# A four-layer decoder trunk on one core: norms that round first, four weight tiles walked together, and 18 products of the identity behind each norm's statistics

## The chip, the cores and the metric

The kernel runs on one core of one Trainium2 chip. The metric is the device time of one execution in microseconds (us), and lower is better. TensorE (PE), VectorE (DVE), ScalarE (ACT), GpSimd (POOL) and the DMA queues run side by side, each in the order of its own program, and wait for one another on semaphores.

## The reference, cut to what matters

One inference step of four layers runs over 512 prompt tokens and 8 sample tokens, 520 columns in all, with 1024 features. Layer i has a token mixer (0 and 3: HGRN2, a gated linear recurrence; 1: sparse attention with an indexer; 2: an S5 state space) and an MLP with a squared ReLU of 4096 hidden features. Each of the eight sublayers ends in a post-norm:

```python
xp = layer_norm(DN_ALPHA * xp + mixer(xp), ln_mix_g[i], ln_mix_b[i])
xp = layer_norm(DN_ALPHA * xp + sq_relu_mlp(xp, mlp_w1[i], mlp_w2[i]), ln_ffn_g[i], ln_ffn_b[i])
```

All arithmetic is float32. So a sublayer's first products with its weights need the norm of the sublayer before.

## The kernel before, in words

Activations stand with features on the 128 partitions: `x` is 8 blocks (k, or m) of 128 x 520. A weight chunk n is 128 output features by 1024 inputs, 512 KB, and a tile T is its product with all 520 columns, accumulated over 8 blocks k into two PSUM banks of `lp`. To keep float32 precision a factor is split into a rounded part and a rest: weights into `wh` (rounded, by ACT, `high`) and `wl` (the rest, by POOL or, in the HGRN layers, DVE, `low`), activations into `xh` (ACT) and `xl` (POOL, `split`). A tile is three products for each block and each half of the columns, `wh*xh`, `wh*xl` and `wl*xh` (lines 1515 to 1517), so 48 products.

Every engine's order is written out by hand. SP streams the 389 chunks into `raw`, which holds 2 (`RAW`). `wh` and `wl` hold 4 chunks (`SPL`), and `high` and `low` are issued `AHEAD = 3` chunks ahead of the tile that TensorE works on. A chunk's `high` waits until the chunk four before it has been used (`chunk_done`). PE waits on `low_count(n)` before it uses chunk n.

At the end of a sublayer `residual` adds a finished tile to `r`, ACT squares it, and DVE and POOL sum rows and squares. PE turns these sums into mean and mean square over the features in the banks of `mb` (`stats`, line 1544). Then comes the norm: on DVE (`norm`) the mean is copied, squared and taken from the mean square (lines 1072 to 1074), ACT takes logarithm and exponential for the reciprocal deviation (554, 555), and then for each of 8 blocks m DVE subtracts the mean (1080) and multiplies (1083) into one of two rows of `lw`, ACT applies gain and shift into `x` (559) and rounds it into `xh` (563), and POOL takes the rest into `xl` (398).

What stands behind this in the programs is what the change touches. POOL's order around an MLP's first norm is

```python
for m in range(KT):
    low_at(tail + m + AHEAD)          # the last one is chunk cm + 2
    square_sum(ln, m)
split(x, 8 * (3 * y["i"] + 2))        # eight blocks
...  low(i * 4 + (c0 + c + AHEAD), ...)   # the first one is chunk cm + 3
```

with cm the MLP's first chunk. ACT's order is the same: `high` of chunk cm + 2, `finish_norm`, then in `hidden(0)` `high` of chunk cm + 3. In the attention layer ACT issues eight small loads and POOL then `low` of the layer's fourth chunk; in an HGRN layer DVE makes it, behind a load and a conversion of the masks (1113, 1120).

On PE a sublayer starts with `pair`: two tiles walked together block by block, as `xl` becomes ready, and then the others one after the other (`tile`). `copy_out`, `copy_tile` and `hidden` on ACT empty the banks; PE starts tile T when `tile_out` says that the tiles up to T - 2 are out.

Of the kernel before, what the change touches and what calls it, by code (L numbers as in the profile page):

```python
# [20 lines left out]
ALU = mybir.AluOpType  # L21
ACT = mybir.ActivationFunctionType
# [83 lines left out]
def trunk(nc, I, O, kinds=KINDS):  # L106
# [134 lines left out]
    sum_ready, stats_ready, var_ready, rstd_ready = sem("sum_ready"), sem("stats_ready"), sem("var_ready"), sem("rstd_ready")  # L241
    norm_ready, x_ready, xh_ready, xl_ready = sem("norm_ready"), sem("x_ready"), sem("xh_ready"), sem("xl_ready")
    x_loaded = [sem(f"x_loaded{i}") for i in range(4)]
# [97 lines left out]
    def low_count(n):  # L341
# [4 lines left out]
        return w_low, n - before + 1  # L346

    block = ctx.enter_context(nc.Block())

# [32 lines left out]
    def _(pool):  # L382
# [10 lines left out]

        def split(src, n0, ms=range(KT)):

            for m in ms:
                pool.wait_ge(xh_ready, n0 + m + 1)
                pool.tensor_tensor(xl[:, m, :], src[:, m, :], xh[:, m, :].bitcast(F32), ALU.subtract  # L398
                                   ).then_inc(xl_ready, 1)
# [28 lines left out]
        for y in plan:  # L428
# [60 lines left out]
            else:  # L489

                clear_sums(ln)
                for m in range(KT):
                    low_at(tail + m + AHEAD)
                    square_sum(ln, m)
            split(x, 8 * (3 * y["i"] + 2))

# [16 lines left out]
            if y["i"] < L - 1:  # L513
                split(x, 8 * (3 * y["i"] + 3))


    @block.scalar
    def _(act):
# [31 lines left out]
        def finish_norm(ln, y, last):  # L550

            act.preload_act_table_set("natural_log_exp_and_others")
            act.wait_ge(var_ready, ln + 1)
            link.step(act.activation(rstd, rstd, ACT.Ln, bias=eps[:, 0:1]))  # L554
            act.activation(rstd, rstd, ACT.Exp, scale=-0.5).then_inc(rstd_ready, 1)
            kind = 2 * (ln % 2)
            for m in range(KT):
                act.wait_ge(norm_ready, 8 * ln + m + 1)
                act.activation(x[:, m, :], lw[:, 6 + m % 2, :], ACT.Identity, scale=lnp[:, kind, y["i"], m:m + 1],  # L559
                               bias=lnp[:, kind + 1, y["i"], m:m + 1]).then_inc(x_ready, 1)  # L560
                if not last:
                    act.wait_ge(x_ready, 8 * ln + m + 1)
                    act.activation(xh[:, m, :], x[:, m, :], ACT.Copy).then_inc(xh_ready, 1)

# [19 lines left out]
        for y in plan:  # L584
            ln = 2 * y["i"]
            c0, t0 = y["c"], y["t"]
            if y["kind"] == 0:
# [14 lines left out]
                def copy_out(h, j):  # L602

                    p, T = h % 2, t0 + 4 * h + j
                    src = lp[:, 2 * (T % 2):2 * (T % 2) + 2, 0:NH2]
                    act.wait_ge(chunk_done, c0 + 4 * h + j + 1)
# [92 lines left out]
            if y["kind"] == 1:  # L699
# [4 lines left out]
                def copy_tile(c, dst, **kw):  # L704
                    act.wait_ge(chunk_done, c0 + c + 1)
                    T = t0 + c
                    act.activation(halves(dst), lp[:, 2 * (T % 2):2 * (T % 2) + 2, 0:NH2], ACT.Copy, **kw
                                   ).then_inc(tile_out, 1)
# [17 lines left out]
                for c in range(1, 5):  # L726
                    high_at(c0 + c + AHEAD)
                    copy_tile(c, qi[:, c - 1, :])
                    if c == 1:

                        act.wait_ge(ki_var, 1)
                        link.step(act.activation(lw[:, 5, :], lw[:, 5, :], ACT.Ln, bias=eps[:, 0:1]))
                        act.activation(lw[:, 5, :], lw[:, 5, :], ACT.Exp, scale=-0.5).then_inc(ki_rstd, 1)
                        act.wait_ge(ki_norm, 1)
                        act.wait_ge(b_loaded, 16 * 8)
                        act.activation(kiT, kiT, ACT.Identity, scale=kiln[:, 0:1], bias=kiln[:, 1:2]).then_inc(ki_ready, 1)
                        act.wait_ge(ki_ready, 1)
                        act.dma_start(O["kidxT"], kiT[0:IDX_DIM, :]).then_inc(kv_stored, 16)
# [247 lines left out]
            for half in range(2):  # L986
                c1, t1 = y["cm"] + 32 * half, y["tm"] + 24 * half
                g1 = HHALF * (2 * y["i"] + half)
                act.wait_ge(tile_out, t1)

                def hidden(i):
                    for c in range(4):
# [4 lines left out]
                        if g1 or not isinstance(i, int) or c >= 2:  # L997
                            act.wait_ge(h_ready, i * 4 + (g1 + c - 1))
                        act.activation(halves(lw[:, 6 + c % 2, :]), lp[:, 2 * (T % 2):2 * (T % 2) + 2, 0:NH2], ACT.Relu  # L999
                                       ).then_inc(tile_out, 1)  # L1000

                hidden(0)
                with act.Fori(1, HHALF // 4) as i:
# [23 lines left out]
    def _(dve):  # L1027
# [41 lines left out]
        def norm(ln, y):  # L1069

            dve.wait_ge(stats_ready, ln + 1)
            link.step(dve.tensor_copy(halves(mean), mb[:, 0:2, 0:NH2]))
            link.step(dve.tensor_tensor(lw[:, 6, :], mean, mean, ALU.mult))
            dve.tensor_tensor(halves(rstd), mb[:, 2:4, 0:NH2], halves(lw[:, 6, :]), ALU.subtract).then_inc(var_ready, 1)
            for m in range(KT):
                if m == 0:
                    dve.wait_ge(var_ready, ln + 1)
                else:
                    dve.wait_ge(x_ready, 8 * ln + m - 1)
                link.step(dve.tensor_tensor(lw[:, 6 + m % 2, :], r[:, m, :], mean, ALU.subtract))  # L1080
# [418 lines left out]
    def _(pe):  # L1499
# [26 lines left out]
        def part(n, T, ks, split=None):  # L1526
# [4 lines left out]
            if KT - 1 in ks:  # L1531
                ins.then_inc(chunk_done, 1)

        def pair(n, T, split, ks=range(KT)):

            for k in ks:
                part(n, T, (k,), split)
                part(n + 1, T + 1, (k,), split)

        def stats(ln, ready, n):  # L1540
# [77 lines left out]
        def dsa(y, c0, t0):  # L1618
            pair(c0, t0, 8 * 3 * y["i"])

            pe.wait_ge(ki_raw, 1)
            pe.wait_ge(b_loaded, 16 * 8)
            for b in range(2):
# [3 lines left out]
            ins.then_inc(ki_stats, 1)  # L1627
            for c in range(2, 5):
                tile(c0 + c, t0 + c)

# [176 lines left out]
        for y in plan:  # L1807
            ln = 2 * y["i"]
            c0, t0 = y["c"], y["t"]
            if y["kind"] == 0:  # L1810
                g0 = 8 * y["j"]
                for h in range(HEADS + 1):
# [102 lines left out]
            for half in range(2):  # L1915
                c1, t1 = y["cm"] + 32 * half, y["tm"] + 24 * half
                s0_ = 0
                if half == 0:

                    pair(c1, t1, 8 * (3 * y["i"] + 2))  # L1920
                    s0_ = 1
# [154 lines left out]
```

## Time and profile before

| what | value |
|---|---|
| median of 3 runs | 3243.29 us (3243.13 to 3245.08) |
| the profiled execution | 3235.7 us |
| its span, first to last instruction | 3233.9 us |
| TensorE busy with products | 2885.5 us, 89% of the span |
| VectorE, ScalarE, GpSimd busy | 46%, 33%, 32% |
| mean granted TensorE clock, of full speed | 0.923 |
| HBM traffic over the span | 82 GB/s |

All durations that follow come from the profiled execution, which took 7.6 us less than the median of the runs. A busy share is a mean over stages; what a change in one stage is worth is read from that stage.

### The profile page before, as it was taken

Reading aid. Unit: us, or ns where it says so; the run is one execution under the profiler, and the core shown is the slowest. Engines: PE = TensorE matmul, PEld = TensorE weight load, DVE = VectorE, ACT = ScalarE, POOL = GpSimd, SP = SyncE. Lnnn points to the kernel's source line nnn. Section 1 sums busy time; section 2 is a strip of 40 time slices with the busy share of each in tenths; the row PEclk is TensorE's granted clock in tenths of the full one; section 3 lists DMA queues with packets and bytes.
Section 4 is the critical chain, followed back from the end, with each engine's and each line's share of the span. In section 5 each row is a group of like instructions: output and inputs, shape, how many; then the busy total and the mean of one; then the engine's idle time right before and its main releaser. Section 6 shows DMA issues by size and latency. Waiting matters only on the chain. (4 is left out here: it accounts for less than half of the span.)

```text
span 3233.9 us, 54787 instructions
## 1 busy us (share of the span) xinstructions
PE 2885.5 (89%) x22296; PEld 2787.9 (86%) x22296; DVE 1479.6 (46%) x2170; ACT 1051.1 (33%) x1612; POOL 1042.7 (32%) x548
## 2 busy tenths in 40 slices
PE   7999789999899998999943777999989998899997
PEld 7999789999769998999942677999989997799997
DVE  4555363251327425506249844713425554461442
ACT  4554432222331434212241223312235554331222
POOL 2000453445523126344430025534440001453442
PEclk9999899999897979999976579999999998899999
DMA  4222122222334322222231012222223221122221
GB/s 138 81 81 80 55 72 85 91 84 85 104 84 164 123 69 78 85 91 91 85 95 23 23 50 79 85 85 91 85 72 100 90 81 56 60 86 83 91 85 65
DMA packets 118301, 267.52 MB, mean 83 GB/s; under 512 B 10274, under 2 KB 57890, under 8 KB 118018
## 3 DMA queue, kind: packets, MB, share of 16 engines
q1 hardware_dynamic: 56592, 206.10, 19.2%
q10 hardware_dynamic: 56434, 41.41, 4.8%
q0 software_dynamic: 5120, 17.83, 1.5%
q8 instruction: 110, 1.80, 0.2%
q14 instruction: 45, 0.37, 0.0%
HBM read 242.24 MB, written 23.07 MB: 82 GB/s over the span
## 5 line engine op out<-in xcount | busy, mean ns | idle before, releaser
L1515 PE MATMUL lp<-xh,wh 128*128 128x260 f32 x4176 | 1225.3, 293 | 129.3 <-POOL xl L398 118.8
L1517 PE MATMUL lp<-xh,wl 128*128 128x260 f32 x4176 | 1202.2, 288 | 0.0
L1516 PE MATMUL lp<-xl,wh 128*128 128x260 f32 x4176 | 1200.6, 287 | 0.0
L388 POOL TENSOR_TENSOR wl<-raw,wh 128x1024 fp32r<-128x1024 f32 x325 | 800.8, 2465 | 934.0 <-ACT wh L525 612.7
L1515 PEld LDWEIGHTS lp<-xh,wh 128*128 128x128 f32 x4176 | 812.3, 195 | 158.3 <-issue 121.8
L1516 PEld LDWEIGHTS lp<-xl,wh 128*128 128x128 f32 x4176 | 811.5, 194 | 0.5
L1517 PEld LDWEIGHTS lp<-xh,wl 128*128 128x128 f32 x4176 | 810.3, 194 | 0.0
L1515 PE MATMUL lp<-hh,wh 128*128 128x260 f32 x2048 | 588.3, 287 | 40.9 <-DVE hl L1489 40.9
L1517 PE MATMUL lp<-hh,wl 128*128 128x260 f32 x2048 | 586.4, 286 | 0.0
L1516 PE MATMUL lp<-hl,wh 128*128 128x260 f32 x2048 | 584.7, 285 | 0.0
L1515 PEld LDWEIGHTS lp<-hh,wh 128*128 128x128 f32 x2048 | 394.3, 193 | 42.5 <-POOL wl L388 42.5
L1516 PEld LDWEIGHTS lp<-hl,wh 128*128 128x128 f32 x2048 | 394.0, 192 | 0.0
L1517 PEld LDWEIGHTS lp<-hh,wl 128*128 128x128 f32 x2048 | 393.5, 192 | 0.0
L1489 DVE TENSOR_TENSOR hl<-lw,hh 128x520 f32 x128 | 313.5, 2449 | 15.8
L525 ACT ACTIVATE wh<-raw 128x1024 fp32r<-128x1024 f32 x192 | 202.7, 1056 | 343.8 <-PE lp L1517 309.1
L533 ACT ACTIVATE wh<-raw 128x1024 fp32r<-128x1024 f32 x197 | 207.6, 1054 | 227.6 <-PE lp L1517 135.9
L1046 DVE SCALAR_TENSOR_TENSOR r<-x,lp 128x520 f32<-128x520 f32 x56 | 39.0, 696 | 460.9 <-PE lp L1517 460.8
L999 ACT ACTIVATE lw<-lp 128x520 f32<-128x520 f32 x128 | 77.5, 605 | 492.1 <-PE lp L1517 492.1
L398 POOL TENSOR_TENSOR xl<-mixA,xh 128x520 fp32r<-128x520 f32 x16 | 20.7, 1322 | 670.1 <-ACT xh L539 670.1
L1487 DVE TENSOR_TENSOR lw<-lw 128x520 f32<-128x520 f32 x128 | 99.7, 779 | 218.3 <-ACT lw L999 216.9
L1044 DVE TENSOR_TENSOR r<-r,lp 128x520 f32<-128x520 f32 x32 | 22.3, 696 | 339.7 <-PE lp L1517 339.7
L406 POOL TENSOR_TENSOR lw<-lw 128x520 f32<-128x520 f32 x56 | 75.3, 1345 | 180.3 <-ACT lw L548 180.3
(327 smaller groups left out, 2970.8 us busy)
## 6 DMA issues: line engine op xcount, KB each, us to landing
raw<-in_wstream SPq DMA_DIRECT2D x389, 512.0 KB, 3.5
s<-in_s_in ACTq DMA_DIRECT2D x16, 512.0 KB, 5.7
out_hg_s<-s ACTq DMA_DIRECT2D x16, 512.0 KB, 3.3
pg<-in_kpages POOLq DMA_DIRECT2D x16, 512.0 KB, 5.1
pg<-in_vpages POOLq DMA_DIRECT2D x16, 512.0 KB, 5.6
bias_rows<-bsm ACTq DMA_DIRECT2D x1, 2560.0 KB
x<-in_xT ACTq DMA_DIRECT2D x4, 520.0 KB, 7.6
out_kT<-r ACTq DMA_DIRECT2D x1, 2080.0 KB, 6.7
```

What stands on the lines that cost most here:

```text
L388: pool.tensor_tensor(wl[:, s, :], raw[:, r_, :], wh[:, s, :].bitcast(F32), ALU.subtract).then_inc(w_low, 1)
L406: pool.tensor_tensor(rsq, rsq, lw[:, 2 + m % 2, :], ALU.add).then_inc(sq_added, 1)
L525: act.activation(wh[:, s, :], raw[:, r_, :], ACT.Copy).then_inc(w_high, 1)
L533: act.activation(wh[:, n % SPL, :], raw[:, n % RAW, :], ACT.Copy).then_inc(w_high, 1)
L999: act.activation(halves(lw[:, 6 + c % 2, :]), lp[:, 2 * (T % 2):2 * (T % 2) + 2, 0:NH2], ACT.Relu).then_inc(tile_out, 1)
L1044: dve.tensor_tensor(halves(r[:, m, :]), halves(r[:, m, :]), src, ALU.add).then_inc(tile_out, 1)
L1046: dve.scalar_tensor_tensor(halves(r[:, m, :]), halves(x[:, m, :]), ALPHA, src, ALU.mult, ALU.add).then_inc(tile_out, 1)
L1487: link.step(dve.tensor_tensor(hq, lw[:, 6 + c % 2, :], lw[:, 6 + c % 2, :], ALU.mult))
L1489: dve.tensor_tensor(lo, hq, hi.bitcast(F32), ALU.subtract).then_inc(h_ready, 1)
L1515: pe.matmul(bank(T, half), wh[:, slot, w], hi[:, k0 + k, t], start=first, stop=False)
L1516: pe.matmul(bank(T, half), wh[:, slot, w], lo[:, k0 + k, t], start=False, stop=False)
L1517: ins = pe.matmul(bank(T, half), wl[:, slot, w], hi[:, k0 + k, t], start=False, stop=last)
```

## The change

In the norm ACT squares the mean out of PSUM and DVE takes it from the mean square; the mean is copied behind that. DVE multiplies by gain and reciprocal deviation in one instruction and uses four rows of `lw` where there were two. ACT makes `xh` first, straight from the row, and then `x`; POOL's `split` waits for both.

On PE `pair` is rebuilt on `lead`: for a block k the products with `xh` of all tiles come first (`wh*xh`, `wl*xh`), and the product with `xl` of block k - 1 behind them. `four` walks four tiles so, blocks 0 to 5 together and 6 and 7 tile by tile, with tiles 2 and 3 in the banks of `mb`; it takes the place of `pair` and two `tile` at the start of the HGRN layers, of the attention layer and of each MLP. In the attention layer the fifth tile then comes ahead of the statistics of the indexer keys. Behind the statistics of each norm but the last PE forms 18 products of the identity with itself, 128 columns of float32, which nothing reads.

```diff
@@ gpsimd
-        def split(src, n0, ms=range(KT)):
+        def split(src, n0, ms=range(KT), made=None):
             for m in ms:
                 pool.wait_ge(xh_ready, n0 + m + 1)
+                if made is not None:
+                    pool.wait_ge(x_ready, made + m + 1)
...
-            split(x, 8 * (3 * y["i"] + 2))
+            split(x, 8 * (3 * y["i"] + 2), made=8 * ln)
@@ scalar, finish_norm
+            act.wait_ge(stats_ready, ln + 1)
+            act.activation(halves(lw[:, 6, :]), mb[:, 0:2, 0:NH2], ACT.Square).then_inc(msq_ready, 1)
             act.wait_ge(var_ready, ln + 1)
...
-                act.activation(x[:, m, :], lw[:, 6 + m % 2, :], ACT.Identity, scale=lnp[:, kind, y["i"], m:m + 1],
-                               bias=lnp[:, kind + 1, y["i"], m:m + 1]).then_inc(x_ready, 1)
+                row, shift = lw[:, NORM_ROWS[m % 4], :], lnp[:, kind + 1, y["i"], m:m + 1]
                 if not last:
-                    act.wait_ge(x_ready, 8 * ln + m + 1)
-                    act.activation(xh[:, m, :], x[:, m, :], ACT.Copy).then_inc(xh_ready, 1)
+                    act.activation(xh[:, m, :], row, ACT.Identity, bias=shift).then_inc(xh_ready, 1)
+                act.activation(x[:, m, :], row, ACT.Identity, bias=shift).then_inc(x_ready, 1)
@@ scalar, attention layer
-                    if c == 1:
+                    if c == 4:
                         act.wait_ge(ki_var, 1)
@@ vector, norm
+            dve.wait_ge(msq_ready, ln + 1)
+            dve.tensor_tensor(halves(rstd), mb[:, 2:4, 0:NH2], halves(lw[:, 6, :]), ALU.subtract).then_inc(var_ready, 1)
             link.step(dve.tensor_copy(halves(mean), mb[:, 0:2, 0:NH2]))
-            link.step(dve.tensor_tensor(lw[:, 6, :], mean, mean, ALU.mult))
-            dve.tensor_tensor(halves(rstd), mb[:, 2:4, 0:NH2], halves(lw[:, 6, :]), ALU.subtract).then_inc(var_ready, 1)
...
-                    dve.wait_ge(x_ready, 8 * ln + m - 1)
+                if m >= 4:
+                    dve.wait_ge(x_ready, 8 * ln + m - 3)
...
-                dve.tensor_tensor(lw[:, 6 + m % 2, :], lw[:, 6 + m % 2, :], rstd, ALU.mult).then_inc(norm_ready, 1)
+                dve.scalar_tensor_tensor(row, row, gain, rstd, ALU.mult, ALU.mult).then_inc(norm_ready, 1)
@@ tensor
+        def lead(tiles, split, ks):
+            ks = list(ks)
+            for at, k in enumerate(ks + [None]):
+                if k is not None:
+                    pe.wait_ge(xh_ready, split + k + 1)
+                    for n, T, in_mb in tiles:
+                        if k == 0:
+                            pe.wait_ge(*low_count(n))
+                            if T >= 2 and not in_mb:
+                                pe.wait_ge(tile_out, T - 1)
+                        piece(n, T, k, False, in_mb, False)
+                if at:
+                    pe.wait_ge(xl_ready, split + ks[at - 1] + 1)
+                    for n, T, in_mb in tiles:
+                        ins = piece(n, T, ks[at - 1], True, in_mb, True)
+                        if ks[at - 1] == KT - 1:
+                            ins.then_inc(chunk_done, 1)
+
+        def four(n, T, split):
+            tiles = [(n + a, T + a, a >= 2) for a in range(4)]
+            lead(tiles, split, range(KT - 2))
+            for one in tiles:
+                lead([one], split, range(KT - 2, KT))
@@ tensor, stats
+            if ln < 2 * L - 1:
+                for _ in range(18):
+                    pe.matmul(lp[:, 0, 0:P], ident[:], ident[:], start=True, stop=True)
@@ tensor, attention layer
-            pair(c0, t0, 8 * 3 * y["i"])
+            four(c0, t0, 8 * 3 * y["i"])
+            tile(c0 + 4, t0 + 4)
             pe.wait_ge(ki_raw, 1)
+            pe.wait_ge(tile_out, t0 + 4)
...
-            for c in range(2, 5):
-                tile(c0 + c, t0 + c)
             pe.wait_ge(ki_var, 1)
@@ tensor, HGRN layer
-                        pair(c0, t0, 8 * 3 * y["i"])
-                        for j in range(2, 4):
-                            tile(c0 + j, t0 + j)
+                        four(c0, t0, 8 * 3 * y["i"])
@@ tensor, MLP
-                    pair(c1, t1, 8 * (3 * y["i"] + 2))
+                    four(c1, t1, 8 * (3 * y["i"] + 2))
...
-                    for c in range(2, 4):
-                        tile(c1 + c, t1 + c)
```

## Rows read from the trace of the kernel before

**Rows 1.** The page, part 1: busy us (share of the span) xinstructions.
```profile
PE 2885.5 (89%) x22296; PEld 2787.9 (86%) x22296; DVE 1479.6 (46%) x2170; ACT 1051.1 (33%) x1612; POOL 1042.7 (32%) x548
```

**Rows 2.** Waits of TensorE: us in total, times, longest.
```profile
PE lp L1515 <- POOL xl L398: 118.8, 21, 19.0
...
PE lp L1515 <- DVE hl L1489: 40.9, 8, 5.1
...
PE mb L1655 <- ACT lw L717: 4.3, 1, 4.3
```

**Rows 3.** Timeline of PE around the last MLP's norm: start, us, engine.
```profile
2814.87 1.04 PE L1544 MATMUL mb<-lw,ones_mean 128*128 128x260 f32 x4
2823.66 0.56 PE L1515 MATMUL lp<-xh,wh 128*128 128x260 f32 x1 [7.75 <-POOL xl L398]
```

**Rows 4.** Timeline of DVE in that norm.
```profile
2816.01 0.70 DVE L1072 COPY lw<-mb 128x520 f32<-128x520 f32 x1 [2.88 <-PE mb L1544]
...
2817.48 0.70 DVE L1074 TENSOR_TENSOR lw<-mb,lw 128x520 f32<-128x520 f32 x1
...
2819.71 0.70 DVE L1083 TENSOR_TENSOR lw<-lw 128x520 f32<-128x520 f32 x1 [0.80 <-ACT lw L555]
...
2822.41 1.67 DVE L1083 TENSOR_TENSOR lw<-lw 128x520 f32<-128x520 f32 x1
```

**Rows 5.** Timeline of ACT in that norm and behind it.
```profile
2818.22 0.73 ACT L554 ACTIVATE lw<-lw,eps 128x520 f32<-128x520 f32 x1 [3.11 <-DVE lw L1074]
2818.98 0.64 ACT L555 ACTIVATE lw<-lw 128x520 f32<-128x520 f32 x1
...
2837.49 1.04 ACT L525 ACTIVATE wh<-raw 128x1024 fp32r<-128x1024 f32 x1
...
2852.55 0.60 ACT L999 ACTIVATE lw<-lp 128x520 f32<-128x520 f32 x1 [3.70 <-PE lp L1517]
```

**Rows 6.** Timeline of POOL before, in and behind that norm.
```profile
2809.48 2.40 POOL L388 TENSOR_TENSOR wl<-raw,wh 128x1024 fp32r<-128x1024 f32 x1
2822.02 3.21 POOL L398 TENSOR_TENSOR xl<-x,xh 128x520 fp32r<-128x520 f32 x2 [10.14 <-ACT xh L563]
...
2836.28 2.70 POOL L398 TENSOR_TENSOR xl<-x,xh 128x520 fp32r<-128x520 f32 x2 [2.16 <-ACT xh L563]
2838.93 2.40 POOL L388 TENSOR_TENSOR wl<-raw,wh 128x1024 fp32r<-128x1024 f32 x1
```

**Rows 7.** Stretches: each engine busy us (instructions), PEclk, DMA share, GB/s.
```profile
2823.66:2829.60 5.94, 5.94 (x27) 5.94 (x28) 5.84 (x7) 3.46 (x5) 3.32 (x3) 0.50 0.00 0
...
2852.50:2921.00 68.50, 68.50 (x576) 68.50 (x575) 46.92 (x38) 18.75 (x24) 30.49 (x12) 1.00 0.28 92
...
1259.80:1262.80 3.00, 3.00 (x14) 3.00 (x15) 2.96 (x3) 1.46 (x2) 2.56 (x2) 0.50 0.00 0
```

**Rows 8.** Timeline of DVE, norm and start of the last HGRN layer.
```profile
2407.94 0.70 DVE L1072 COPY lw<-mb 128x520 f32<-128x520 f32 x1 [2.88 <-PE mb L1544]
...
2434.72 2.36 DVE L1120 TENSOR_TENSOR wl<-raw,wh 128x1024 fp32r<-128x1024 f32 x2
```

**Rows 9.** Timeline of ACT there: the copy of the fourth tile.
```profile
2446.15 0.60 ACT L620 ACTIVATE lw<-lp 128x520 f32<-128x520 f32 x1 [3.46 <-PE lp L1517]
```

**Rows 10.** Timeline of DVE at the start of the first layer.
```profile
30.05 1.22 DVE L1120 TENSOR_TENSOR wl<-raw,wh 128x1024 fp32r<-128x1024 f32 x1
```

**Rows 11.** Timeline of ACT there: the copy of the fourth tile.
```profile
45.20 0.60 ACT L620 ACTIVATE lw<-lp 128x520 f32<-128x520 f32 x1 [4.19 <-PE lp L1517]
```

**Rows 12.** Timeline of DVE, norm ahead of the attention layer.
```profile
816.58 0.70 DVE L1072 COPY lw<-mb 128x520 f32<-128x520 f32 x1 [2.88 <-PE mb L1544]
```

**Rows 13.** Timeline of POOL at the start of the attention layer.
```profile
843.53 2.35 POOL L388 TENSOR_TENSOR wl<-raw,wh 128x1024 fp32r<-128x1024 f32 x1 [4.01 <-ACT wh L533]
```

**Rows 14.** Timeline of PE there: first product of the indexer weights.
```profile
863.68 7.18 PE L1635 MATMUL mb<-bsm,x 128*128 128x8 f32 x48
```

**Rows 15.** Chain that ended last, TensorE on 128 fp32 columns: start, us.
```profile
2749.73 0.89 PE mb L1575 x8
```

More of the change, by code:

```diff
@@ L241, in trunk @@
     sum_ready, stats_ready, var_ready, rstd_ready = sem("sum_ready"), sem("stats_ready"), sem("var_ready"), sem("rstd_ready")
-    norm_ready, x_ready, xh_ready, xl_ready = sem("norm_ready"), sem("x_ready"), sem("xh_ready"), sem("xl_ready")
+    msq_ready, norm_ready, x_ready, xh_ready, xl_ready = sem("msq_ready"), sem("norm_ready"), sem("x_ready"), sem("xh_ready"), sem("xl_ready")
     x_loaded = [sem(f"x_loaded{i}") for i in range(4)]
@@ L346, in low_count, with out_banks @@
         return w_low, n - before + 1
+    def out_banks(T, in_mb=False):
+        return (mb if in_mb else lp)[:, 2 * (T % 2):2 * (T % 2) + 2, 0:NH2]
+    NORM_ROWS = (6, 7, 2, 3)
     block = ctx.enter_context(nc.Block())
@@ L513, in _ @@
             if y["i"] < L - 1:
-                split(x, 8 * (3 * y["i"] + 3))
+                split(x, 8 * (3 * y["i"] + 3), made=8 * (ln + 1))
     @block.scalar
@@ L604, in copy_out @@
                     p, T = h % 2, t0 + 4 * h + j
-                    src = lp[:, 2 * (T % 2):2 * (T % 2) + 2, 0:NH2]
+                    src = out_banks(T, h == 0 and j >= 2)
                     act.wait_ge(chunk_done, c0 + 4 * h + j + 1)
@@ L706, in copy_tile @@
                     T = t0 + c
-                    act.activation(halves(dst), lp[:, 2 * (T % 2):2 * (T % 2) + 2, 0:NH2], ACT.Copy, **kw
+                    act.activation(halves(dst), out_banks(T, 2 <= c < 4), ACT.Copy, **kw
                                    ).then_inc(tile_out, 1)
@@ L989, in _ @@
                 act.wait_ge(tile_out, t1)
+                first = 0
                 def hidden(i):
@@ L998, in hidden @@
                             act.wait_ge(h_ready, i * 4 + (g1 + c - 1))
-                        act.activation(halves(lw[:, 6 + c % 2, :]), lp[:, 2 * (T % 2):2 * (T % 2) + 2, 0:NH2], ACT.Relu
+                        act.activation(halves(lw[:, 6 + c % 2, :]), out_banks(T, half == 0 and i is first and c >= 2), ACT.Relu
                                        ).then_inc(tile_out, 1)
-                hidden(0)
+                hidden(first)
                 with act.Fori(1, HHALF // 4) as i:
@@ L1071, in norm @@
             dve.wait_ge(stats_ready, ln + 1)
+            dve.wait_ge(msq_ready, ln + 1)
+            dve.tensor_tensor(halves(rstd), mb[:, 2:4, 0:NH2], halves(lw[:, 6, :]), ALU.subtract).then_inc(var_ready, 1)
             link.step(dve.tensor_copy(halves(mean), mb[:, 0:2, 0:NH2]))
-            link.step(dve.tensor_tensor(lw[:, 6, :], mean, mean, ALU.mult))
-            dve.tensor_tensor(halves(rstd), mb[:, 2:4, 0:NH2], halves(lw[:, 6, :]), ALU.subtract).then_inc(var_ready, 1)
             for m in range(KT):
+                row, gain = lw[:, NORM_ROWS[m % 4], :], lnp[:, 2 * (ln % 2), y["i"], m:m + 1]
                 if m == 0:
                     dve.wait_ge(var_ready, ln + 1)
-                else:
-                    dve.wait_ge(x_ready, 8 * ln + m - 1)
-                link.step(dve.tensor_tensor(lw[:, 6 + m % 2, :], r[:, m, :], mean, ALU.subtract))
+                if m >= 4:
+                    dve.wait_ge(x_ready, 8 * ln + m - 3)
+                link.step(dve.tensor_tensor(row, r[:, m, :], mean, ALU.subtract))
                 if m == 0:
                     dve.wait_ge(rstd_ready, ln + 1)
-                dve.tensor_tensor(lw[:, 6 + m % 2, :], lw[:, 6 + m % 2, :], rstd, ALU.mult).then_inc(norm_ready, 1)
+                dve.scalar_tensor_tensor(row, row, gain, rstd, ALU.mult, ALU.mult).then_inc(norm_ready, 1)
         dve.wait_ge(consts_set, 7)
@@ L1532, in part, with piece @@
                 ins.then_inc(chunk_done, 1)
-        def pair(n, T, split, ks=range(KT)):
-            for k in ks:
-                part(n, T, (k,), split)
-                part(n + 1, T + 1, (k,), split)
+        def piece(n, T, k, low_, in_mb, last):
+            w, slot = slice(k * P, (k + 1) * P), n % SPL
+            for half in range(2):
+                t, out = slice(half * NH2, (half + 1) * NH2), out_banks(T, in_mb)[:, half, :]
+                if low_:
+                    ins = pe.matmul(out, wh[:, slot, w], xl[:, k, t], start=False, stop=last and k == KT - 1)
+                else:
+                    pe.matmul(out, wh[:, slot, w], xh[:, k, t], start=k == 0, stop=False)
+                    ins = pe.matmul(out, wl[:, slot, w], xh[:, k, t], start=False, stop=False)
+            return ins
+        def lead(tiles, split, ks):
[15 more added lines that the diff above has]
+                            ins.then_inc(chunk_done, 1)
+        def pair(n, T, split, ks=range(KT)):
+            lead([(n, T, False), (n + 1, T + 1, False)], split, ks)
+        def four(n, T, split):
[3 more added lines that the diff above has]
+                lead([one], split, range(KT - 2, KT))
         def stats(ln, ready, n):
@@ L1916, in _ @@
                 c1, t1 = y["cm"] + 32 * half, y["tm"] + 24 * half
-                s0_ = 0
                 if half == 0:
-                    pair(c1, t1, 8 * (3 * y["i"] + 2))
-                    s0_ = 1
+                    four(c1, t1, 8 * (3 * y["i"] + 2))
                 g1 = HHALF * (2 * y["i"] + half)
                 if half == 0:
-                    for c in range(2, 4):
-                        tile(c1 + c, t1 + c)
                     lo_, hi_ = 1, HHALF // 4
```

## The prediction, made before the change was run

> **What bounds the kernel now.** I began with the page: TensorE is busy for 89% of the span [rows 1], so a change counts by what it does to the stretches in which TensorE stands. The list of TensorE's waits names them: the first products of a sublayer (line 1515) waited 118.8 us, in 21 waits, for POOL's `xl` [rows 2]. The largest share lies behind the norms. Six of the eight are followed at once by products (the one ahead of the S5 layer and the last are not).
>
> The timelines of the four engines in the last MLP's norm show one of the six; I count from the end of the statistics on PE, 2814.87 + 1.04 = 2815.91, and the first product comes at 2823.66, 7.75 us later [rows 3]. On DVE three steps run from 2816.01 to 2818.18, ACT's logarithm and exponential follow, and the first multiplication starts at 2819.71, or at 3.80 [rows 4, 5]. From there DVE and POOL take turns: a DVE instruction of 0.70 us takes 1.67 when a `split` is running [rows 4]. The eighth `split` ends at 2838.98 [rows 6]: 19.27 us for DVE's sixteen less one instructions and POOL's eight.
>
> What the reader should see next is which work is queued behind the norm. POOL's last `low` ahead of it starts at 2809.48 (chunk cm + 2), and the next one, of chunk cm + 3, only at 2838.93 behind the eighth `split`; it ends at 2841.33, or at 25.42 [rows 6]. ACT's `high` for it stands behind ACT's part of the norm too, at 2837.49 [rows 5]. Before, this hurts nobody. Only the fourth tile needs chunk cm + 3, and it is over at 2852.5 [rows 5], so with 48 products at the steady pace (576 products in 68.50 us [rows 7], 0.119 each, 5.7 a tile) it began at 2846.8, 5.5 us after its weights were there. So the four tiles are over at 36.6.
>
> The clock matters as well: behind the gap TensorE ran at 0.50 of its speed, the 1.2 GHz level, for 27 products in 5.94 us; behind another norm for 14 in 3.00 [rows 7].
>
> **The change, part by part.** *The statistics.* Two of DVE's three steps leave the path; ACT's square comes in, 0.64 like the exponential [rows 5]. The sum is 0.10 + 0.64 + DVE 0.74 + 0.76 + 0.64 and a handover of 0.07: 2.95 in place of 3.80, so 0.85 is saved. With a square of 0.73, like the logarithm, it is 0.76. The mean's copy and the first subtraction lie beside the logarithm and the exponential, as long as they are.
>
> *The eight blocks.* DVE keeps 16 instructions on two SBUF operands, POOL its 8, and they still take turns, so I leave the 19.27. Rounding first brings `xh` forward by one ACT instruction, but `split` now waits for `x`, which is as late as `xh` was. Four rows let DVE run ahead of ACT, not of POOL; I allow 1 us either way. Queued behind POOL's waits is still `low` of chunk cm + 3. It ends at 25.42 - 0.85 = 24.57.
>
> *Four tiles.* At block 0 `lead` waits for `low_count` of each of its tiles, the fourth included. The first `xh` is there at about 2.95 + 0.70 + 0.73 = 4.4. PE does the products of block 0 with `xh` for three tiles (2 halves, 2 products: 12) and then waits for chunk cm + 3 until 24.57. Everything else that it could do stands behind that wait, the other blocks of the three ready tiles too. That nothing passes a waiting product is what the trace shows at line 1655, where PE stood 4.3 us for ACT [rows 2] with products of the next tile behind it.
>
> The Trainium skill says the same in "TensorE: Matmul & The Clock Gate", Part 2: only weight loads are pulled ahead, products stay in program order. By that rule the sum is the one worked out here; were products free to pass, it would be that of the first rival below.
>
> After the wait 180 products are left: 180 x 0.119 = 21.4. The clock will be low again after so long a gap: 27 products in 5.94 cost 2.7 more than at full speed, 14 in 3.00 cost 1.3 [rows 7]; I take 2.0. The four end at 24.57 + 21.4 + 2.0 = 48.0 where they ended at 36.6: 11.4 lost.
>
> The Trainium skill (the same page, Part 1) says that idle TensorE falls back to the low level and steady work lifts it. By it the 18 products buy nothing here, since a much longer gap follows them; did they carry the clock over it, 2.0 at each of seven places, 14 us, would come off the sum.
>
> *What follows the four.* The tiles now end 12 products, 1.4 us, apart. The fifth tile waits until three are copied out, and ACT's third copy waits until DVE has squared and split the first. That one is out 4.3 us ahead of the end; ACT takes 0.6, DVE three steps of 0.7 when alone, but POOL's `low` of 2.40 [rows 6] can come between two of them twice, and the third copy takes 0.6: late by nothing to 3.8. I take 2.0, so 13.4 for an MLP and 53.6 for four.
>
> *The last HGRN layer.* The statistics end 0.10 before 2407.94. DVE's `low` of the fourth chunk, behind the masks, ends at 2434.72 + 1.18, at 28.06 [rows 8]; the fourth tile was over at 2446.15, at 38.3 [rows 9]. Now: 28.06 - 0.85 + 21.4 + 2.0, and 0.6 for a copy that the fifth tile waits for: 51.2, or 12.9 lost. *The first layer* has no norm ahead of it: 30.05 + 1.22 = 31.27 [rows 10], + 21.4 + 2.0 + 0.6 = 55.3, against 45.2 [rows 11]: 10.1.
>
> *The attention layer.* Statistics end at 816.48 [rows 12], `low` of the fourth chunk at 845.88, at 29.40 [rows 13], and the indexer's weights (line 1635) came at 863.68, at 47.2 [rows 14]. Now the four end at 29.40 - 0.85 + 21.4 + 2.0 = 52.0; the fifth chunk's parts (copy 0.60, square 0.64, `high` 1.04, `low` 2.40 from 4.3 before the end) cost 0.4; the fifth tile 5.7; the key statistics, twice the 4 pieces of [rows 3], 1.9; and PE then waits for three DVE steps, 2.2 [rows 4], which lay under tiles before. So 62.2: 15.0 lost. ACT's chain for the keys and the store of `kidxT` move behind that and lie beside the indexer's products, 7.18 [rows 14]. POOL's page loads keep their place behind the fourth chunk.
>
> *Gains elsewhere.* The S5 layer's norm and the last give 0.85 each. Where `pair` stays (two places at the end of each HGRN layer, the attention output, the S5 output) eight products with `xh`, 1.0 us or more, run while POOL makes `xl`, 1.35 [rows 6]: 1.0 each, 6.0 in all, between 0 and 8. *The 18 products* cost nothing: 36 pieces of 0.111 [rows 15], 4.0 us, end ahead of the first `xh`; if `xh` came earlier, each us of the rest would be on the path.
>
> **The sum.** 53.6 + 12.9 + 10.1 + 15.0 - 1.7 - 6.0 = 83.9 us. The profiled execution of 3235.7 becomes 3319.6; the median of the runs is 7.6 above it, so 3243.3 + 83.9 = 3327. With the bounds of the clock, of what follows the four and of the gains it lies between +69 and +102: 3312 to 3345.
>
> **Rivals.** *The four run as they read* (faster). If chunk cm + 3 were there when PE comes to it, 192 products from 4.4 on end at 27.2: 9.4 gained at each MLP, 11.1 at the last HGRN layer, 37.0 against 47.2 in the attention layer; with the other gains 66.6 us, 3177. It decides at 13.2 after the statistics (36.6 - 21.4 - 2.0): a `low` earlier than that makes the change a gain, a later one a loss. For it: POOL stands idle for 10.14 us ahead of the first `split` [rows 6], and the slot is free once the tile before is done. Against it: the order of POOL's and ACT's programs, which [rows 5, 6] show and the diff leaves alone. Chance 0.08.
>
> *The delay is taken up later.* If DVE or the weight stream paced what follows, half of it could vanish: +42, 3285. For it: the second product of each MLP half waits 5.1 us for `hl`, 40.9 us in all [rows 2]. Against it: that wait hangs on the last hidden tile and moves along, and behind the four TensorE is busy without a break, 68.50 of 68.50 us [rows 7]. Chance 0.06.
>
> *The change does nothing on balance*, if the `low` came near 13: chance 0.02, within 6 us of 3243.
>
> **Chances and range.** The forecast has 0.84. A measurement of this kernel can tell about 0.2%, 6.5 us, from no change. Faster 0.08, within 0.2% 0.02, slower 0.90. The range reaches from the case of the half that vanishes to a little above the upper bound: 3284 to 3350.
>
> **What the profile will show.** Right: after the 18 products and 12 products at line `piece`, one wait of PE for `wl` of some 18 us behind each of six norms, and 13 us or so in the first layer; the first DVE multiplication 2.95 after the statistics; the granted clock at 0.50 behind the wait; the fourth tile over at 48; in the attention layer a wait of PE for DVE ahead of the indexer's weights. Wrong: no wait for `wl`, or one that ends before 13; a gap between tiles after the four far above 3.8; DVE and POOL taking much less than 19 us for the eight blocks.

## The result, and the profile after

The changed kernel takes 3342.32 us, the median of 4 runs (3331.96 to 3345.84), against 3244.18 for the kernel before (4 runs, 3243.13 to 3258.04): a ratio of 1.0287 with the interval 1.0251 to 1.0323, so slower by 2.9%. The forecast was 3327, with a range of 3284 to 3350. The profiled execution took 3343.43 us, 107.7 more than the one of before, where the sum of the prediction had 83.9. Two executions of the runs further down are left out of the ratios, one of e3's ten (3768.12 us) and one of the 28 of the kernel before that ran beside e1 to e4 (4847.1 us), whose granted clock over the whole span was 0.711 and 0.628.

Part 1 of the page of the changed kernel answers to [rows 1]:

```profile
PE 2918.1 (87%) x22548; PEld 2823.5 (84%) x22548; DVE 1469.7 (44%) x2162; ACT 1051.6 (31%) x1620; POOL 1048.4 (31%) x548
```

TensorE is busy 32.6 us more (the 7 x 18 added products and time at the low clock), in a span 107.7 us longer: most of what was lost is TensorE standing still. The list of its waits says for what (us in total, times, longest), beside [rows 2]:

```profile
PE mb L1554 <- POOL wl L394: 94.7, 5, 21.6
...
PE lp L1527 <- DVE hl L1501: 41.2, 8, 5.3
PE mb L1554 <- DVE wl L1132: 32.6, 2, 20.3
PE lp L1554 <- ACT xh L547: 31.7, 5, 12.2
...
PE lp L1554 <- ACT xh L586: 15.9, 1, 15.9
...
PE lp L1527 <- ACT lw L1010: 5.1, 4, 1.3
```

The 21 waits for `xl` are no longer the first line. In their place stand 51.0 us for `xh` (lines 547, 586 and 571, 31.7, 15.9 and 3.4) and seven waits for `wl`, 127.3 us: six behind norms, and one at the start of the first layer. All are at a product into `mb`: at the fourth tile, behind the 12 products of block 0 of the other three. The wait for `hl` is what it was.

TensorE around the last MLP's norm, to be held against [rows 3]:

```profile
2911.76 1.04 PE L1592 MATMUL mb<-lw,ones_mean 128*128 128x260 f32 x4
2912.64 4.18 PE L1606 MATMUL lp<-ident 128*128 128x128 f32 x36
2917.40 0.39 PE L1554 MATMUL lp<-xh,wh 128*128 128x260 f32 x1 [0.58 <-ACT xh L571]
...
2937.37 0.58 PE L1554 MATMUL mb<-xh,wh 128*128 128x260 f32 x1 [18.28 <-POOL wl L394]
...
2961.85 0.38 PE L1527 MATMUL lp<-xh,wh 128*128 128x260 f32 x1 [1.27 <-ACT lw L1010]
```

The statistics end at 2912.80. The identity products follow, then 12 products of three tiles, the first 4.60 us after the statistics where it was 7.75 [rows 3]. Then TensorE stands for 18.28 us. The last row is the first product of the fifth tile: the four were over 1.27 us before it, at 2960.58, or 47.8 us after the statistics. POOL and DVE there, beside [rows 4, 6]:

```profile
2906.37 2.40 POOL L394 TENSOR_TENSOR wl<-raw,wh 128x1024 fp32r<-128x1024 f32 x1
2918.11 3.34 POOL L406 TENSOR_TENSOR xl<-x,xh 128x520 fp32r<-128x520 f32 x2 [9.34 <-ACT x L572]
...
2934.97 2.34 POOL L394 TENSOR_TENSOR wl<-raw,wh 128x1024 fp32r<-128x1024 f32 x1
```

```profile
2915.82 0.76 DVE L1095 SCALAR_TENSOR_TENSOR lw<-lw,lnp 128x520 f32<-128x520 f32 x1 [0.21 <-ACT lw L565]
```

The reader should see that POOL is idle for 9.34 us ahead of the first `split`, and makes the `wl` that TensorE waits for only behind the eighth. It is ready at 2937.31, 24.51 us after the statistics. The stretches behind the wait (PE, PEld, DVE, ACT, POOL busy, granted clock, DMA) show the clock at 0.50 first and at 1.00 from about 2940.5 on:

```profile
2937.40:2939.00 1.60, 1.60 (x7) 1.60 (x8) 0.00 (x0) 0.00 (x0) 0.00 (x0) 0.50 0.41 69
...
2940.50:2941.50 1.00, 1.00 (x11) 1.00 (x10) 0.00 (x0) 0.00 (x0) 0.00 (x0) 1.00 0.00 0
```

The starts of the attention layer and of the last HGRN layer (PE's timeline):

```profile
870.45 0.59 PE L1554 MATMUL mb<-xh,wh 128*128 128x260 f32 x1 [21.58 <-POOL wl L394]
...
906.31 10.41 PE L1686 MATMUL mb<-bsm,x 128*128 128x8 f32 x48 [2.58 <-DVE lw L1213]
...
2507.27 0.58 PE L1554 MATMUL mb<-xh,wh 128*128 128x260 f32 x1 [20.30 <-DVE wl L1132]
```

To see where the rest is, I cut both spans at the end of each norm's statistics. The table has the difference to the profiled execution of before, in us, for the change and for the experiments that follow (four MLPs in one column):

| kernel | first layer | MLPs | attention | S5 | last HGRN | sum |
|---|---|---|---|---|---|---|
| predicted | +8.1 | +53.6 | +14.0 | -1.9 | +10.9 | +84.7 |
| the change | +14.9 | +48.6 | +17.8 | +2.9 | +24.0 | +108.2 |
| e1: `wl` early | +11.0 | -22.2 | -8.1 | +2.7 | -2.9 | -19.4 |
| e2: two together | -1.5 | -12.3 | +4.3 | +2.1 | +10.1 | +2.7 |
| e3: three together | -0.1 | -18.2 | -1.7 | +2.7 | +4.8 | -12.6 |
| e4: e1, no identity products | +12.3 | -14.3 | -8.0 | -1.1 | -1.5 | -12.6 |
| e5: norm alone | +0.4 | -8.5 | +2.9 | +2.5 | +10.8 | +8.2 |
| e6: identity products alone | +4.8 | +0.5 | +3.5 | -1.7 | +4.3 | +11.4 |
| e7: e2, attention as before | -1.6 | -13.3 | -5.3 | +1.5 | +1.2 | -17.5 |
| e8: placed by readiness | +7.4 | -27.5 | -1.5 | +2.2 | -7.1 | -26.6 |
| e9: e8, attention as e1 | +2.3 | -26.2 | -7.9 | +2.5 | -5.4 | -34.6 |

The predicted row is the prediction's sum laid out by stage; the last norm's 0.85 lies behind the last cut. These are single executions. The MLP column repeats best: e8 and e9 have the same MLPs and differ by 1.3 us in the four, though by 2.5 in the one behind the S5 layer. The HGRN columns do not repeat: e8 and e9 have the same first layer and differ by 5.1 us in it. Why is told at the end. Verdicts on a whole kernel therefore go by the medians, and verdicts on a part by its stage.

### The profile page after: what moved, and what is told of

Its sections match the earlier page's. It is cut to its first block and busy times, and to the rows that moved or that the text cites. A ratio compares the mean times of both kernels' runs of the same rounds, so it can differ in the third digit from the quotient of the medians.

```text
span 3341.6 us, 55340 instructions
## 1 busy us (share of the span) xinstructions
PE 2918.1 (87%) x22548; PEld 2823.5 (84%) x22548; DVE 1469.7 (44%) x2162; ACT 1051.6 (31%) x1620; POOL 1048.4 (31%) x548
## 5 line engine op out<-in xcount | busy, mean ns | idle before, releaser
L1527 PE MATMUL lp<-xh,wh 128*128 128x260 f32 x3600 | 1049.1, 291 | 14.8 <-POOL wl L394 5.2
L1529 PE MATMUL lp<-xh,wl 128*128 128x260 f32 x3600 | 1031.3, 286 | 0.0
L1528 PE MATMUL lp<-xl,wh 128*128 128x260 f32 x3600 | 1029.2, 286 | 0.0
L1527 PEld LDWEIGHTS lp<-xh,wh 128*128 128x128 f32 x3600 | 694.1, 193 | 36.6 <-issue 25.9
L1528 PEld LDWEIGHTS lp<-xl,wh 128*128 128x128 f32 x3600 | 693.5, 193 | 0.4
L1529 PEld LDWEIGHTS lp<-xh,wl 128*128 128x128 f32 x3600 | 692.6, 192 | 0.0
L1501 DVE TENSOR_TENSOR hl<-lw,hh 128x520 f32 x128 | 289.7, 2263 | 15.8
L1499 DVE TENSOR_TENSOR lw<-lw 128x520 f32<-128x520 f32 x128 | 118.5, 926 | 277.6 <-ACT lw L1010 272.6
L1554 PE MATMUL mb<-xh,wh 128*128 128x260 f32 x224 | 63.3, 309 | 127.3 <-POOL wl L394 94.7
```

The lines of the kernel that those rows point to most:

```text
L1499: link.step(dve.tensor_tensor(hq, lw[:, 6 + c % 2, :], lw[:, 6 + c % 2, :], ALU.mult))
L1501: dve.tensor_tensor(lo, hq, hi.bitcast(F32), ALU.subtract).then_inc(h_ready, 1)
L1527: pe.matmul(bank(T, half), wh[:, slot, w], hi[:, k0 + k, t], start=first, stop=False)
L1528: pe.matmul(bank(T, half), wh[:, slot, w], lo[:, k0 + k, t], start=False, stop=False)
L1529: ins = pe.matmul(bank(T, half), wl[:, slot, w], hi[:, k0 + k, t], start=False, stop=last)
L1554: pe.matmul(out, wh[:, slot, w], xh[:, k, t], start=k == 0, stop=False)
```

## The experiments

My theory: the loss is one order, `high` and `low` of the fourth chunk behind the whole norm, and every other part of the change is worth something or nothing. The rival: the new walk or the new norm is itself slow, and the wait for `wl` only shows it. Each experiment has 4 to 10 runs. Ratios are to runs of the kernel before on the same chip, with medians of 3243.49 (e1 to e4), 3246.4 (e5 to e8) and 3246.63 us (e9). No experiment differs from the kernel before by 2%; what is called a gain has an interval that ends below 1.

**e1: the fourth chunk's weights ahead of the norm.** The walk and the norm stay as in the change, ACT's `high` and POOL's `low` move to where POOL stood idle:

```diff
@@ gpsimd
+            low_at(y["cm"] + AHEAD)
             split(x, 8 * (3 * y["i"] + 2), made=8 * ln)
@@ scalar
+            high_at(y["cm"] + AHEAD)
...
             finish_norm(ln, y, False)
```

The same ahead of the attention layer and the last HGRN layer (there by POOL instead of DVE), each taken out at its old place. The first layer has no norm and stays.

> The changed kernel, with the fourth chunk's rounding (ACT) and rest (POOL) moved ahead of the norm at every place with four tiles but the first layer's start. Order theory (the four wait because the rest of the fourth chunk is queued behind the norm): TensorE's 18 us waits for wl vanish, four tiles are over some 27 us after the statistics instead of 47.8, about 20 us less at each of six places, 3190 to 3220 us. Rival (walking four tiles, the mb banks or the denser start cost the time by themselves): 3300 or more.

Measured: 3222.84 us, ratio 0.9929 (0.99 to 0.9958), 119.5 us under the change's median, and a little above the expected range. TensorE and POOL in the last MLP's norm:

```profile
2803.05 4.18 PE L1615 MATMUL lp<-ident 128*128 128x128 f32 x36
2807.92 0.39 PE L1563 MATMUL lp<-xh,wh 128*128 128x260 f32 x1 [0.70 <-ACT xh L576]
...
2832.53 0.38 PE L1536 MATMUL lp<-xh,wh 128*128 128x260 f32 x1 [1.33 <-ACT lw L1017]
```

```profile
2802.13 2.35 POOL L394 TENSOR_TENSOR wl<-raw,wh 128x1024 fp32r<-128x1024 f32 x1 [2.95 <-ACT wh L546]
2808.63 3.38 POOL L406 TENSOR_TENSOR xl<-x,xh 128x520 fp32r<-128x520 f32 x2 [4.16 <-ACT x L577]
```

The `low` lies under the statistics and is done at 2804.48, 1.27 us after their end at 2803.21. No wait for `wl` is left in the four tiles. They are over at 2831.20, 28.0 us after the statistics (the prediction's first rival had 27.2 for this case; the change 47.8, before 36.6). The order is the cause: moving it alone takes 119 us off. What kept e1 above its range: the first layer's own wait of 12.33 us, which this edit leaves, and the norm behind the S5 layer, where `high` waited 5.34 us for its chunk's transfer and pushed the norm back, so that this MLP gained 0.6 and the others 6.6 to 8.3.

**e2 and e3: fewer tiles together, the weights' order as in the change.** The first two tiles walk all blocks together and the others follow one by one (e2); or three walk blocks 0 to 5 together, and the fourth tile follows alone (e3). The edit of e2:

```diff
-            lead(tiles, split, range(KT - 2))
-            for one in tiles:
-                lead([one], split, range(KT - 2, KT))
+            lead(tiles[:2], split, range(KT))
+            for one in tiles[2:]:
+                lead([one], split, range(KT))
```

> The changed kernel, with two tiles walked together and the third and fourth alone behind them (still in the mb banks); the norm, the 18 products and the attention layer's order stay. Order theory: no wait for the fourth chunk, since it is there when its tile comes; the norm's 0.85 us and the earlier starts remain as gains, 3210 to 3235 us. Rival (norm, identity products or the attention layer's order cost the time): above 3243 us.

> The changed kernel, with three tiles walked together, whose chunks are there, and the fourth alone behind them. Order theory: three tiles are over at about 24 and the fourth at about 30 us after the statistics (36.6 before), 3195 to 3220 us. Rival (walking tiles together costs the time): between e2 and the changed kernel, above 3260 us.

Measured: e2 3235.49 us, 0.998 (0.9956 to 1.0004), just above its range and not to be told from before; e3 3224.64 us, 0.994 (0.9915 to 0.9965), likewise above its range. With the late `low` left where it is, not asking for it early is enough to lose nothing, and three tiles, whose weights are all there, gain 3.7 to 5.7 us at each MLP. In the last one e3's three tiles were over at 27.3 and the fourth at 33.1 us after the statistics, where 24 and 30 were expected. TensorE's waits for `xh` in e2:

```profile
PE lp L1554 <- ACT xh L571: 32.0, 36, 1.7
```

Two tiles have too few products to fill the time until the next block: 36 short waits, 32.0 us. Three tiles fill more of it, with 18 such waits and 13.4 us in e3, and four fill it: in the change there are 6, 3.4 us, one ahead of each walk.

**e4: e1 without the 18 products.** One edit, the three lines in `stats` taken out.

> As e1_early, without the 18 products of the identity. If these hold the clock over the gap, the first products behind each of six norms run at half clock for 14 to 27 products again: 8 to 16 us more than e1_early. If they buy nothing: within 3 us of e1_early.

Measured: 3233.7 us, 0.9961 (0.9941 to 0.9982), 10.9 more than e1, inside what was expected; the intervals of the two ratios overlap, so the size is rough. TensorE's list of waits shows 32.4 us in 6 waits for the first `xh` where e1 has 8.3, which is only the products' own time. What is lost is behind it. The stretches from the statistics on, of e4 and then of e1:

```profile
2807.80:2811.70 3.90, 0.03 (x1) 0.00 (x0) 2.74 (x5) 2.13 (x4) 1.29 (x1) 0.83 0.31 91
2811.70:2816.50 4.80, 3.97 (x18) 3.97 (x19) 4.73 (x6) 3.73 (x6) 3.25 (x2) 0.50 0.09 35
2816.50:2822.00 5.50, 5.50 (x45) 5.50 (x45) 5.39 (x6) 3.04 (x5) 3.04 (x3) 0.94 0.01 3
```

```profile
2807.00:2808.20 1.20, 0.50 (x5) 0.31 (x4) 1.17 (x3) 1.06 (x2) 0.00 (x0) 1.00 0.52 212
2808.20:2831.20 23.00, 22.99 (x192) 22.78 (x191) 17.82 (x16) 12.75 (x19) 14.74 (x10) 1.00 0.00 1
```

After 4.71 us without a product the clock is at 0.50, the 1.2 GHz level, and 18 products take 4.0 us. In e1, with 0.70 us, it stays at 1.00 and 192 products take 23.0 us. That is 2.1 to 2.9 us at three MLPs (stages of 395.6 against 393.4 in the last) and 0.7 at the one behind the S5 layer.

**e5, e6 and e7: one part of the change alone.** e5 has the norm and nothing of the walk; e6 has only the 18 products; e7 is e2 with the attention layer's start as before (two tiles together, key statistics, three tiles):

```diff
-            four(c0, t0, 8 * 3 * y["i"])
-            tile(c0 + 4, t0 + 4)
+            pair(c0, t0, 8 * 3 * y["i"])
...
             ins.then_inc(ki_stats, 1)
+            for c in range(2, 5):
+                tile(c0 + c, t0 + c)
```

> The kernel before with the new norm alone (square on ACT, four rows, rounded part first, split waiting for both); pair, tiles and the attention layer's order as before. The prediction's term: 0.85 us at each of eight norms, some 3236 us. Rival (the norm's new order delays POOL's split): 3243 us or more.

> The kernel before with the 18 products of the identity alone. They fill 4.2 of the 7.75 us gap. If the clock stays up over the remaining 3.5 us, the first products run at full speed, but pair is then fed by xl, so nothing or at most 2 us a norm: 3231 to 3244 us. Rival (the products delay something): above 3247 us.

> As e2_two, with the attention layer's start as in the kernel before (two tiles, key statistics, three tiles). If the moved key statistics cost PE a wait for DVE and the chain behind it, the stage from the statistics of the first MLP to those of the attention layer falls from 439.9 to some 434 us and the time by 4 to 6 us. Rival: the same as e2_two, and the stage is longer for another reason.

Measured: e5 3250.92 us, 1.0005 (0.9984 to 1.0026), no gain where one was expected. e6 3248.14 us, 1.0013 (0.9993 to 1.0033), none either. Both times lie in the ranges of the rivals, but the kernel before took 3246.4 us on that chip, and the rows below show neither delay. e7 3223.78 us, 0.9937 (0.9917 to 0.9957), some 12 under e2, which ran on another chip, where 4 to 6 were expected.

In e5 the last MLP's norm is faster as the prediction had it, 7.08 us to the first product in place of 7.75:

```profile
2833.63 0.56 PE L1521 MATMUL lp<-xh,wh 128*128 128x260 f32 x1 [7.08 <-POOL xl L402]
```

and three of the MLP stages are 2.5 to 2.8 us shorter. That is more than the 0.67 us of the gap, and it is the clock: in the last MLP's stage TensorE idles 20.3 us where it idled 19.8, and its same products take 377.4 us in place of 380.3, at a mean clock of 0.98 against 0.97. The last HGRN stage of that execution is 10.8 us longer, with the same products, and the medians show no gain. In e6 the products stand in a gap that they do not fill (timeline, then stretches):

```profile
2827.15 4.18 PE L1558 MATMUL lp<-ident 128*128 128x128 f32 x36
2835.07 0.56 PE L1515 MATMUL lp<-xh,wh 128*128 128x260 f32 x1 [3.74 <-POOL xl L398]
```

```profile
2831.50:2835.10 3.60, 0.03 (x1) 0.06 (x1) 3.53 (x5) 2.80 (x4) 1.67 (x2) 0.88 0.00 0
2835.10:2841.00 5.90, 5.90 (x27) 5.90 (x28) 5.80 (x7) 3.46 (x5) 3.29 (x3) 0.50 0.00 0
```

The first product still waits for `xl`, 3.74 us behind them, and finds the clock at 0.50. The 18 products pay only together with the walk that puts `xh` first and so begins 0.6 or 0.7 us behind them. e7's attention stage is 9.6 us shorter than e2's, which prices the new order of that layer when two tiles walk together. Another 8.9 us between these two profiles lie in the last HGRN layer, which the edit doesn't touch.

**e8 and e9: each start by what is ready there.** e8 is e1 with two tiles together in the first layer, three in the S5 layer's MLP (its fourth chunk back at the old place), and the key statistics ahead of the fifth tile. e9 puts the fifth tile back ahead of them:

```diff
@@ e8 against e1
-                        four(c0, t0, 8 * 3 * y["i"])
+                        four(c0, t0, 8 * 3 * y["i"], 4 if y["i"] else 2)
...
-                    four(c1, t1, 8 * (3 * y["i"] + 2))
+                    four(c1, t1, 8 * (3 * y["i"] + 2), 3 if y["kind"] == 2 else 4)
@@ e9 against e8
             four(c0, t0, 8 * 3 * y["i"])
+            tile(c0 + 4, t0 + 4)
...
             ins.then_inc(ki_stats, 1)
-            tile(c0 + 4, t0 + 4)
```

> As e1_early, with two tiles together at the start of the first layer (its fourth chunk can't be early), three in the S5 layer's MLP with the fourth chunk's rounding left behind the norm, and the key statistics of the attention layer ahead of the fifth tile. Order theory: 11 us come back in the first layer, 3 in that MLP, 2 in the attention layer: 3203 to 3212 us, faster than every kernel so far. Rival: within 3 us of e1_early.

> The kernel of the run with everything placed by when its weights are ready (e8), with one block of the attention layer back in the change's order: the fifth tile ahead of the statistics of the indexer keys. In e8 TensorE stood 8.32 us (845.15 to 853.47) ahead of these statistics, because the fourth tile's copy, which frees their banks, stands on ACT behind a high that waited 5.95 us for its weight DMA; the stage from norm to norm took 434.1 us, against 427.5 in e1, where the fifth tile fills that time. Theory (the fifth tile first hides the copy's wait): the attention stage falls back to 426.5 to 429 us, no wait of over 3 us there, and the whole comes to 3197 to 3207, some 6 under e8. Rival (the stream of the weights is what is late, and the order only moves the wait): the stage stays above 432 and the time at 3204 to 3213.

Measured: e8 3207.25 us, 0.9881 (0.9845 to 0.9917), in its range. Its MLP behind the S5 layer went from 0.6 to 6.1 us gained, but its attention stage lost most of e1's gain. PE's and ACT's timelines of e8 say why:

```profile
853.47 2.07 PE L1686 MATMUL mb<-lw,ones_idx 128*128 128x260 f32 x4 [8.32 <-issue]
```

```profile
851.82 1.06 ACT L547 ACTIVATE wh<-raw 128x1024 fp32r<-128x1024 f32 x1 [5.95 <-DMA raw<-in_wstream]
852.78 0.58 ACT L723 ACTIVATE qi<-mb 128x520 f32<-128x520 f32 x1
```

The statistics go into the banks that the fourth tile leaves; its copy stands on ACT behind a `high` that waits 5.95 us for its chunk. The fifth tile fills that time. e9 measured 3205.29 us, 0.9863 (0.9832 to 0.9895). Its attention stage is 427.7 us against 434.1, inside the theory's 426.5 to 429, and the largest wait at its start is 2.30 us:

```profile
848.51 1.11 PE L1687 MATMUL mb<-lw,ones_idx 128*128 128x260 f32 x4 [0.96 <-issue]
...
852.81 1.45 PE L1696 MATMUL mb<-bsm,x 128*128 128x8 f32 x6 [2.30 <-DVE lw L1224]
```

A wait of 4.25 us for ACT further on (line 1716) stands in the kernel before too, with 4.32 (line 1655), so "no wait of over 3 us" holds for the start only. The time lies in the ranges of the theory and of the rival, and by the medians, from two chips, e9 and e8 can't be told apart; by the stage the order is worth 6.4 us. e9 has the lowest median of the study, 1.4% under the kernel before and 137 us under the change.

## Why the prediction was right, step by step

The mechanism came as forecast, a wait for the fourth chunk's `wl` behind each of six norms and in the first layer. That the time landed in the range owes something to luck: the 107.7 us between the two profiles are above the upper bound of 102 that the sum gave itself, the 98.1 between the medians are below it, and terms that were too large and too small cancelled in part.

- *The statistics and the eight blocks.* Predicted 2.95 us to the first multiplication and 24.57 to the end of `low`. Measured 3.02 and 24.51. DVE and POOL go on taking turns (19.20 us for the eight blocks, 19.27 before), and four rows change nothing in that.
- *Four tiles.* Right in kind and size: 12 products, then one wait, with everything that was ready queued behind it; over at 47.8 us after the statistics where 48.0 was worked out. That products do not pass a waiting one is the rule from the Trainium skill's "TensorE: Matmul & The Clock Gate", Part 2, and the 18.28 us wait, with three tiles' next blocks behind it, agrees.
- *The first rival* was the case that e1 made: with `low` at 1.27 us after the statistics instead of 24.51 the four end at 28.0 (27.2 by the rival) and the change turns into a gain. The rival was to decide at 13.2, and the two measured cases lie on either side of that. Its gain was too large: 6.6 to 8.3 us for an undisturbed MLP where 9.4 was worked out. The prediction was wrong to give products that are free to pass the time of this rival. The fourth tile would still wait for its late weights, and e3, in which nothing that is ready stands behind that wait, was over at 33.1, not at 27.2.
- *What follows the four.* The wait was 1.27 us where I took 2.0 from 0 to 3.8. That, and 0.2 in the four, are 3.7 of the 5.0 by which the MLPs' 48.6 fell short of 53.6; the other 1.3 are not traced.
- *The attention layer.* `wl` came after 21.58 us of waiting, and the wait of TensorE for DVE ahead of the indexer's weights is there with 2.58 (2.2 predicted). The stage lost 17.8 where 14.0 was the sum with its output's gain. The indexer's weights began 63.7 us after the statistics where 62.2 was worked out, and their 48 products took 10.41 us, at a granted clock of 0.50, where before they took 7.18 [rows 14], at 0.73. The sum had no term for that.
- *The first layer and the last HGRN layer.* The starts are as predicted: waits of 12.32 and 20.30 us, and in the last layer the four over 49.8 us after the statistics (50.6 predicted). The stages lost 14.9 and 24.0 in place of 8.1 and 10.9. These 19.9 us are the term that the sum lacked. Most of them are the clock, in parts of the layers that the change does not touch (last section). The stretches of the first and the last HGRN layer, before and then in the change, show it:

```profile
0.00:416.44 416.44, 374.49 (x2896) 357.35 (x2896) 203.48 (x354) 193.53 (x326) 58.07 (x46) 0.96 0.27 87
2407.83:2815.91 408.08, 375.57 (x2897) 357.69 (x2896) 211.92 (x355) 197.67 (x331) 51.35 (x32) 0.95 0.24 77
```

```profile
0.00:431.32 431.32, 381.79 (x2898) 363.73 (x2899) 203.48 (x354) 193.60 (x326) 58.12 (x46) 0.95 0.27 84
2480.68:2912.80 432.12, 390.15 (x2934) 371.31 (x2934) 211.41 (x354) 197.71 (x332) 51.72 (x32) 0.91 0.23 72
```

For the same products TensorE is busy 7.3 us longer in the first layer and, without the 4.2 us of the identity products, 10.4 in the last, where the sum had 2.0 for each start; its mean clock falls from 0.96 to 0.95 and from 0.95 to 0.91. The rest of the 19.9 is not traced.

- *Gains elsewhere.* The last HGRN layer's two `pair` waits fell from 13.9 to 12.2 and from 4.3 to 2.9 us, 1.7 and 1.4 where I took 1.0. The S5 stage took 2.9 us more where 1.9 less was predicted. The runs do not settle that one. The stage is at -1.7 and 0 with the old norm (e6 and before), at +1.5 to +2.9 with the new norm, and at -1.1 in e4, which has the new norm too. It goes with TensorE's waits at one line of the S5 layer (1886 before, 1935 in the change), for which the profile names no cause: 8.0 us in before, e4 and e6, and 14.7 to 18.8 in all others. Why they grow stays open.
- *The 18 products.* Free in the change, as said, and of no use there: the 18.28 us behind them brought the clock down all the same. What they are worth where nothing long follows is e4 against e1: some 10.9 us over seven norms, where 14 was the figure for that case.

So five of the terms hold to a few us, and the excess over 83.9 is the two HGRN layers' 19.9 and S5's 4.8, less the MLPs' 5.0, with 3.8 from the attention layer and 0.4 at the last norm.

## What to carry to other kernels

Before tiles are walked together, find for each engine in turn when the last of their operands is made, by the order of that engine's program and not by when it is idle: one operand behind a long run of work on POOL turned a gain of 0.7% into a loss of 2.9%. Filler products that hold the clock and a faster chain ahead of them showed no gain in the whole time one by one; with an order of products that starts on its first result the whole gave some 20 (e1) to 41 us (e9), so such parts have to be tried together (the order without the two was not tried). A wait that is moved takes its neighbours along: the copy that frees a bank can stand behind a weight transfer that nobody waited for before.

## What was not expected of the hardware

An HGRN layer works through eight heads, one after the other. With the same 314 products a head took 39.5, 41.1 or 45.8 us. Two heads of the last layer in the changed kernel and a stretch inside the next one, and then two heads of before (the granted clock in the third column from the right):

```profile
2695.10:2740.90 45.80, 45.38 (x314) 42.95 (x313) 22.47 (x40) 20.75 (x36) 0.00 (x0) 0.85 0.24 72
2740.90:2780.40 39.50, 39.09 (x314) 37.13 (x313) 22.48 (x40) 20.76 (x37) 0.00 (x0) 1.00 0.26 82
...
2806.56:2811.50 4.94, 4.94 (x26) 3.22 (x26) 2.36 (x4) 0.00 (x0) 0.00 (x0) 0.93 0.34 106
2811.50:2822.00 10.50, 10.50 (x50) 10.49 (x50) 1.92 (x2) 2.70 (x4) 0.00 (x0) 0.50 0.01 2
```

```profile
2485.60:2525.10 39.50, 39.09 (x314) 37.13 (x314) 22.51 (x41) 20.75 (x36) 0.00 (x0) 1.00 0.26 83
2604.05:2645.10 41.05, 40.63 (x314) 38.68 (x314) 22.49 (x40) 20.75 (x36) 0.00 (x0) 0.96 0.25 79
```

The head at 45.8 us has a granted clock of 0.85 on the mean, and inside the next one it was 0.50 for 10.50 us in which TensorE was busy for all 10.50, with 50 products, 19 of them a tile's and nearly all others of 128 columns or of one. It fell in the row before, in which TensorE was busy too, for 4.94 of 4.94 us. The Trainium skill ("TensorE: Matmul & The Clock Gate", Part 1) ties the low level to idle time; these two rows have none that the profile shows, so what brought the clock down there stays open. In which heads the clock falls differs from profile to profile, and e8 and e9 show it for one and the same first layer: two of its heads took 45.2 us in e8, and one 45.3 in e9. The six heads that I compared in the last layer took 254.4 us in the changed kernel and 241.7 before, 12.7 of the 13.1 us by which the last HGRN stage missed the sum. That it is this that also spreads the medians' runs (3331.96 to 3345.84) fits with the granted clock of the whole span, 0.922 in the fastest of the four and 0.917 in the slowest, but was not tried by itself.
